# A transformer trunk layer with x, y and both LayerNorms laid out features first

### What does this kernel compute?

```python
def trunk_layer(x, ...):
    mix, new_conv, new_ssm, new_k, new_v = token_mixers(x, ...)   # in-projection, conv, SSD scan, band attention, w_out
    h = layer_norm(DEEPNORM_ALPHA * x + mix, ln1_g, ln1_b)
    y = layer_norm(DEEPNORM_ALPHA * h + swiglu(h, w_gate, w_up, w_down), ln2_g, ln2_b)

def layer_norm(x, g, b):
    mu = mean(x, axis=-1); var = mean(square(x - mu), axis=-1)
    return (x - mu) * rsqrt(var + LN_EPS) * g + b

def swiglu(h, w_gate, w_up, w_down):
    return (silu(h @ w_gate) * (h @ w_up)) @ w_down
```

### What does the change do?

The host hands x in as [tile, 128, 8, 512] (feature on partition, feature block, token) and takes y back that way. hb becomes one buffer [128, 8, 512] per parity. The stages "xt", "ht", "hts", "ha", "ob", "la", "lb", "kvo" and the products "tail" are gone. Out-projection and down product put out features on partitions: the out-projection has 64 products of 128 columns per block where it had 16 of 512, the down product 22 of 512 columns for each of 8 feature blocks where it had 22 of 256 for each of 16 quarters. LayerNorm's sums over features: VectorE and GpSimd fold the 8 feature blocks to one, and a product with a matrix of 1/1024 ("sm" for LayerNorm 1, "tm" for LayerNorm 2) sums over partitions and puts the mean on all of them. LayerNorm 1 is applied in "n1", LayerNorm 2 in "n2" and "n3". The ring has 7 slots, w_down is packed in 11 full pieces, and x in bf16 is loaded straight to xT.

```diff
-NPC, RING = 43, 6
+NPC, RING = 42, 7
+DN_FROM = (0, 6, 11, 17, 22)
...
-    x_d = din("x", [TALL, 1024])
+    x_d = din("x", [LAST, 128, 8, 512])
...
         def projections(t):
+            u = t - 1
+            n1 = [("n1", u, c) for c in range(8)]
+            tail_of = [("oa", u, 3), ("os", u, 3)]
+            last2 = [("tm", t - 2, 0)], [("tv", t - 2, 0)]
...
+            if t == NT:
+                return tail_of + last2[0] + last2[1] + [("sm", u, 0), ("sv", u, 0)] + n1
+            out = [("kvh", t, 0), ("q", t, 0)] + tail_of + [("q", t, 1)] + last2[0] + [("k", t, 0)] + last2[1]
+            out += [("v", t, 0), ("dt", t, 0), ("hal", t, 0)]
+            out += [("sm", u, 0), ("sv", u, 0)]
...
+            for i in range(4):
+                out += [("x", t, i)] + n1[2 * i:2 * i + 2]
...
+            for i in range(11 if t > 1 else 0):
+                gu.append(("gu", t - 1, i))
+                if t > 2:
+                    gu += [("n2", t - 2, c) for c in range(8)[2 * i:2 * i + 2]]
+                    gu += [("n3", t - 2, c) for c in range(8)[2 * i - 2:2 * i]] if i else []
...
-                ORDER += dn[:16]
-                ends = {(3, 0): [("la", 0)], (3, 1): [("la", 1), ("lb", 0)], (2, 2): [("lb", 1)], (3, 2): [("la", 2)],
-                        (2, 3): [("lb", 2)], (3, 3): [("la", 3), ("lb", 3)]}
-                for dq, b in ((2, 0), (2, 1), (3, 0), (3, 1), (2, 2), (3, 2), (2, 3), (3, 3)):
-                    u = 2 * (4 * dq + b)
-                    ORDER += dn[u:u + 2] + [(st, LAST, bb) for st, bb in ends.get((dq, b), [])]
+                ORDER += dn + [("tm", LAST, 0), ("tv", LAST, 0)]
+                for c in range(0, 8, 2):
+                    ORDER += [("n2", LAST, c), ("n2", LAST, c + 1), ("n3", LAST, c), ("n3", LAST, c + 1)]
...
         def pool_program():
...
+                elif st == "dn" and i % 4 == 3 and i > 3:
...
+                        fold(run[:, 0, :], y[:, 0, :] if c == 1 else run[:, 0, :], y[:, c, :], pool_run, n + 1)
+                        e.wait_ge(act_sq2, 8 * (t - 1) + c + 1)
+                        fold(run[:, 1, :], run[:, 1, :], sq2[:], pool_run, n + 2)
+                elif st == "n2" and not (t == LAST and i % 2):
+                    y = hb[t % 2][:, i, :]
+                    e.wait_ge(act_rstd2, t)
+                    e.tensor_tensor(out=y, in0=y, in1=mean2, op=ALU.subtract).then_inc(pool_n2, 1)
+                    e.wait_ge(pool_n2, N2[(t, i)] - 1)
+                    e.tensor_tensor(out=y, in0=y, in1=rstd2, op=ALU.mult).then_inc(pool_n2, 1)
...
         def pe_program():
...
-                    for dh in range(2):
+                    for c in range(8):
                         for kc in range(8):
-                            m = e.matmul(bank(k + dh), mix[par][:, kc, :], wout[:, kc, dh * 512:(dh + 1) * 512],
+                            m = e.matmul(pair(k)[:, cols(c)], wout[:, kc, cols(c)], mix[par][:, kc, :],
                                          start=kc == 0, stop=kc == 7)
                     m.then_inc(pe_oa, 1)
-                elif st == "ht":
-                    if i == 0:
-                        e.wait_ge(act_n1, no("ob", t, 3))
-                    rot["ht"] += 1
-                    pt = bank(claim([4 + rot["ht"] % 4], ("ht", t, i)))
-                    for b in range(4):
-                        m = e.transpose(pt[:, cols(b)], hb[t % 2][b][:, cols(i)], ident_f)
-                    m.then_inc(pe_ht, 1)
...
+                elif st == "sm":
+                    k = two(("sm", t, i), 0, True)
...
+                        e.matmul(bank(k), mean_r, ss1[:, 0, :].bitcast(F32R), start=True, stop=True)
+                        e.matmul(bank(k + 1), mean_r, ss1[:, 1, :].bitcast(F32R), start=True, stop=True).then_inc(pe_sm, 1)
...
                             for kc in range(8):
+                                if j == 0 and up == 0:
+                                    e.wait_ge(act_n1, no("n1", t, kc) - no("n1", t, 0) + 8 * (t - 1) + 1)
                                 m = e.matmul(pt, sl[:, kc, cols(jj)], hT[:, kc, :], start=kc == 0, stop=kc == 7)
...
+                    for f in range(DN_FROM[part], DN_FROM[part + 1]):
+                        w, k = P_D + (22 * c + f) // 16, (22 * c + f) % 16
+                        if k == 0:
+                            piece_here(e, t, w)
+                        m = e.matmul(pt, slot_f[slot_of(t, w)][:, k, :], act_b[:, f, :], start=f == 0, stop=f == 21)
...
         def act_program():
...
+                elif st == "dn" and i % 4 == 3:
+                    c = i // 4
+                    e.wait_ge(*EV[("dn", t, c)])
...
+                    elif c > 1:
+                        e.wait_ge(pool_run, 14 * (t - 1) + 2 * (c - 1))
...
         def dve_program():
...
+                elif st == "n1" and t:
+                    h, k = hb[t % 2][:, i, :], BK[("sm", t, 0)]
+                    e.tensor_tensor(out=h, in0=h, in1=bank(k), op=ALU.subtract).then_inc(dve_n1, 1)
...
+                    e.scalar_tensor_tensor(out=h, in0=h, scalar=ag1[:, i:i + 1], in1=bank(k + 1), op0=ALU.mult,
+                                           op1=ALU.mult).then_inc(dve_n1, 1)
```

More of the change, by code:

```diff
@@ L11 @@
 AF = mybir.ActivationFunctionType
+AX = mybir.AxisListType
 ALU = mybir.AluOpType
@@ L172, in build @@
         rrs = [sb(f"rrs{i}", [128, 2]) for i in range(2)]
[L174 to L194, removed]
+        sq = sb("sq", [128, 1024])
+        sq2 = sb("sq2", [128, 512])
+        ss1 = sb("ss1", [128, 2, 512])
+        ss2 = sb("ss2", [128, 2, 512])
+        run = sb("run", [128, 2, 512])
+        mean2, rstd2 = run[:, 0, :], run[:, 1, :]
+        mean_w = sb("mean_w", [128, 128])
+        ag1 = sb("ag1", [128, 8])
+        ab1 = sb("ab1", [128, 8])
+        tails = [sb(f"tail{j}", [128, 8, 3]) for j in range(2)]
+        early = hb[0][:].rearrange("p c t -> p (c t)")
+        decay_e = early[:, 0:1024].rearrange("p (h l) -> p h l", h=8)
+        MT_e = [early[:, 1024 + 512 * i:1536 + 512 * i].bitcast(BF16).rearrange("p (h l) -> p h l", h=8)
+                for i in range(2)]
         def ix(t, b):
@@ L301, in mixer_slots @@
                 steps.pop()
-            for k in range(len(blocks) + 3):
-                s_ = []
+            for k in range(len(blocks) + 2):
+                s_ = [("sm", 0, 0), ("sv", 0, 0), ("n1", 0, 0)] if t == 1 and k == 3 else []
                 for st, lag, half in steps:
@@ L335, in first_projections @@
             return out
[L337 to L341, removed]
+        ORDER = [("w0", 0, 0)]
         for t in range(1, NT + 1):
[L343 to L361, removed]
+            ORDER += first_projections() if t == 1 else projections(t)
+            if t < NT - 1:
+                ORDER.append(("xb", t + 1, 0))
             conv = []
@@ L366, in build @@
                     conv += [("cs", t, c - 1)] if c else []
-            gu = [("gu", t - 1, i) for i in range(11)] if t > 1 else []
-            if t == 2:
[L370 to L376, removed]
+            gu = []
+            for i in range(11 if t > 1 else 0):
[3 more added lines that the diff above has]
+                    gu += [("n3", t - 2, c) for c in range(8)[2 * i - 2:2 * i]] if i else []
+            ORDER += interleave(gu, conv) if gu else conv
+            dn = [("dn", t - 1, i) for i in range(32)] if t > 1 else []
+            if t == 2:
+                for c in range(8):
+                    dn.insert(dn.index(("dn", 1, min(4 * c + 4, 31))) + 1, ("dns", 1, c))
             before_stage = {"dtb": 3, "ya": 1, "oa": 1, "pv": 1, "mt": 3}
-            xts = [("xt", t + 1, c) for c in range(4)] if t > 1 and t + 1 < NT else []
             if t < NT:
                 ms = mixer_slots(t)
-                main = sum(ms[:-2], [])
-                end = ms[-2] + ms[-1]
+                main = sum(ms[:-1], [])
+                end = ms[-1]
                 first = main.pop([item[0] for item in main].index("sc"))
@@ L438, in build @@
                 XN[(t, c)] = n
+        N1, n = {}, 0
+        for st, t, i in ORDER:
+            if st == "n1":
+                n += 2 if t else 4
+                N1[(t, i)] = n
+        roots_before, n = {}, 0
+        for st, t, i in ORDER:
+            n += st == "sv"
+            if st == "os":
+                roots_before[(t, i)] = n
+        N2, n = {}, [0, 0]
+        for st, t, i in ORDER:
+            if st == "n2":
+                j = t == LAST and i % 2
+                n[j] += 2
+                N2[(t, i)] = n[j]
         LOADS, load_no = [], {}
         for it in range(1, NT + 1):
-            for t, ws in ((it, {1: FIRST, 2: SECOND}.get(it, range(P_G))), (it - 1, range(P_G, NPC))):
+            for t, ws in ((it, {1: FIRST, 2: SECOND}.get(it, STEADY)), (it - 1, range(P_G, NPC))):
                 if 1 <= t < NT:
@@ L451, in cast_here, with ends_in @@
             return t == 1 and w not in AHEAD
+        def ends_in(w):
+            last = min(16 * (w - P_D) + 15, 175)
```

(91 more changed lines are left out.)

597 lines of the change are left out of this document (284 added, 313 removed).

### What does the profiler show before the change?

How to read it: one execution, slowest core, us unless ns; L and a number is a source line. 1 busy time by engine, 2 the same in 40 slices (tenths; PEclk the granted TensorE clock), 3 DMA queues, 4 the chain that set the end, 5 groups by cost and what they waited for, 6 DMA issues and landing times.

```text
span 1688.6 us, 32081 instructions; the slowest of 8 cores (1677.9 to 1688.6 us)
## 1 busy us (share of the span) xinstructions
PE 1560.1 (92%) x11058; PEld 954.5 (57%) x11058; DVE 978.6 (58%) x1502; ACT 598.9 (35%) x974; POOL 485.8 (29%) x506
## 2 busy tenths in 40 slices
PE   2779799899999999999999999999999999997996
PEld 2544455577446754576446754576446754575455
DVE  1468456484666747485656647485656637485214
ACT  1466332333333433344333433344333433344110
POOL 0101133112920155012900164012900165013803
PEclk9889899999999999999999999999999999999998
DMA  9888479854663255623663345623663345512642
GB/s 223 157 178 130 90 152 216 183 116 160 193 191 101 100 174 164 180 79 130 198 194 87 115 159 173 169 86 122 195 192 90 109 155 163 168 70 82 200 132 105
DMA packets 69766, 248.23 MB, mean 147 GB/s; under 512 B 8246, under 2 KB 8630, under 8 KB 69148
## 3 DMA queue, kind: packets, MB, share of 16 engines
q1 hardware_dynamic: 55376, 196.86, 36.2%
q0 software_dynamic: 13936, 48.78, 15.7%
q10 hardware_dynamic: 300, 0.55, 0.1%
HBM read 244.64 MB, written 39.87 MB: 168 GB/s over the span
## 4 chain that ended last, share of the span: by engine, by line
PE 83%; DVE 6%; issue 4%; DMA 3%; ACT 2%; POOL 1%; ACTq 1%; SPq 0%; DVEq 0%; POOLq 0%
PE bank L952 36%; PE bank L984 16%; PE bank L767 8%; PE bank L922 6%; PE bank L754 3%; PE bank L931 2%; DMA sb_cf<-cf 2%; PE bank L852 1%; DMA sb_slot<-wp 1%; PE bank L837 1%; PE bank L841 1%; PE bank L796 1%; PE bank L872 1%; DVE sb_l_st L1213 1%; PE bank L783 1%
## 5 line engine op out<-in xcount | busy, mean ns | idle before, releaser
L952 PE MATMUL bank<-sb_hT,sb_slot 128*128 128x512 bf16 x2816 | 610.7, 379 | 2.3 <-DVE sb_hT L1427 1.4
L952 PEld LDWEIGHTS bank<-sb_hT,sb_slot 128*128 128x128 bf16 x2816 | 274.7, 98 | 332.1 <-issue 3.0
L984 PE MATMUL bank<-sb_slot,sb_act 128*128 128x256 bf16 x2816 | 332.5, 274 | 12.3 <-DMA sb_slot<-wp 5.6
L984 PEld LDWEIGHTS bank<-sb_slot,sb_act 128*128 128x128 bf16 x2816 | 272.6, 98 | 59.3 <-issue 20.2
L1447 DVE TENSOR_TENSOR sb_act<-sb_sgf,bank 128x512 bf16<-128x512 f32 x176 | 118.2, 683 | 260.9 <-PE bank L952 254.6
L1282 DVE SCALAR_TENSOR_TENSOR sb_F<-sb_pre,sb_cf,sb_F 128x512 f32<-128x512 bf16 x192 | 248.1, 1292 | 16.9 <-ACT sb_F L1078 3.3
L1179 ACT ACTIVATE sb_sgf<-bank 128x512 f32<-128x512 f32 x176 | 105.1, 597 | 403.6 <-PE bank L952 360.7
L593 POOL TENSOR_TENSOR sb_hb<-sb_hb,sb_cf 128x1024 f32<-128x1024 f32 x61 | 152.1, 2494 | 25.7 <-ACT sb_hb L1190 25.1
L767 PE MATMUL bank<-sb_xT,sb_slot 128*128 128x512 bf16 x704 | 158.4, 382 | 0.0
L595 POOL TENSOR_TENSOR sb_hb<-sb_hb,sb_cf 128x1024 f32<-128x1024 f32 x61 | 151.9, 2490 | 8.7
L645 POOL TENSOR_SCALAR sb_rms<-sb_rss 128x2 f32<-128x2 f32 x33 | 6.3, 190 | 412.3 <-ACT sb_gn L1151 412.3
(11 more groups left out here) (233 smaller groups left out, 1843.9 us busy)
## 6 DMA issues: line engine op xcount, KB each, us to landing
sb_slot<-wscr SPq DMA_DIRECT2D x286, 512.0 KB, 4.4
sb_hb<-x SPq DMA_DIRECT2D x32, 512.0 KB, 10.0
y<-sb_hb POOLq DMA_DIRECT2D x32, 512.0 KB, 3.8
sb_slot<-wp POOLq DMA_DIRECT2D x26, 512.0 KB, 9.7
wscr<-sb_slot SPq DMA_DIRECT2D x26, 512.0 KB, 8.0
sb_slot<-wscr SPq DMA_DIRECT2D x28, 384.0 KB, 6.0
sb_hT<-x POOLq DMA_DIRECT2D x28, 256.0 KB, 9.5
wscr<-wp POOLq DMA_DIRECT2D x13, 512.0 KB, 12.9
```

Source lines behind the costliest of these rows:

```text
L952: m = e.matmul(pt, sl[:, kc, cols(jj)], hT[:, kc, :], start=kc == 0, stop=kc == 7)
L984: m = e.matmul(pt[:, 0:256], act_b[:, f, cols(b)], w_, start=f == 0, stop=f == 21)
```

### How long did it take before?

| what | value |
|---|---|
| time before, median of 3 (lowest to highest) | 1689.91 us (1689.67 to 1691.1) |
| the profiled execution: span of its slowest core | 1688.6 us |
| spans of its 8 cores | 1677.9 to 1688.6 us |
| granted TensorE clock of the slowest core, mean | 0.982 |
| TensorE (PE) busy | 1560.1 us, 92% |
| VectorE (DVE) busy | 978.6 us, 58% |
| ScalarE (ACT) busy | 598.9 us, 35% |
| GpSimd (POOL) busy | 485.8 us, 29% |
| gate and up products, 128x512 bf16, x2816 | 610.7 us |
| TensorE product in F32R of 128x512, x66 | 25.9 us |
| GpSimd TENSOR_TENSOR on 128x1024 f32, mean of one | 2494 ns |
| VectorE TENSOR_TENSOR PSUM to SBUF, 128x512, mean of one | 683 to 692 ns |

### What happened to the run time?

New time over old: 1.0191, so slower.

The kernel became slower: 1723.07 us, median of 5 runs, where the kernel before took 1690.27 us on the same chips; the ratio is 1.0191, 95% interval 1.0176 to 1.0206, so +1.8 to +2.1%.

A forecast was written before the change was run, and what follows sets the result against it. The prediction took TensorE to bound the kernel, busy 1560.1 of 1688.6 us. Work 75 us less plus 13 of waits gave 88; minus 12, 14 and 5 left 57 us less, 1633 us, range 1603 to 1668.

The forecast's parts named there:

- TensorE sheds its transposes: TensorE's stream: transposes of normalized rows, 36.2 us plus up to 14.0 of waits, and of x, 17.5 plus up to 9.2, go.
- The 13 us of waits that were counted as gone: TensorE's waits at the shed transposes: of 23 us, 13 were counted as gone.
- The down product sheds 27 us by having 512 columns in place of 256: Down product: 2816 products at 0.118 us (332.5) become 1408 at 0.217 us (305), 27 us less.
- The out-projection takes 8 us more and the sums with ones 13: TensorE: 2112 out-projection products of 128 columns take 129 us, not 120.6; 32 products with ones at 0.39 us add 13.
- About 15 us of shed work at the start count in the sum: TensorE sheds about 15 us: tile-1 transposes, extra products for the small outputs, half the sample's down product.
- the start is bound by the weights' transfers: Start of the kernel: it stays bound by the transfers of the weights; no size given.
- TensorE's work falls by 75 us: TensorE's whole work sum: 36 + 18 + 15 + 27 - 8 - 13 = 75 us less.
- The last LayerNorm 1 costs 12 us more: Before the last gate products: the new chain needs about 22 us where TensorE idles 9.5, 12 us more.
- The end costs 14 us more: After the last down product: second LayerNorm, sums and store take about 24 us where some 10 follow, 14 more.
- The new folds hold up the mixers by 5 us: Mixers: GpSimd folds of about 1.25 us delay the mixers' reciprocal roots, ScalarE waits; 5 us over the run.
- The strongest way to the other side: 28 mixer blocks: waits on GpSimd folds hold ScalarE and VectorE about 3.5 us a block, giving 1700 us; slower: 0.09.

### Why was the prediction wrong?

Forecast: 1633 us, 57 less. Measured: 1723.07 against 1690.27 us, 33 more. **The main cause**: the change won 19.6 us in the projections between the tiles, by taking the transposes out, and lost more in LayerNorm chains. By stage, the two LayerNorms of the last tile, which no later products cover, cost 9.8 and 22.6 us (less 3.0 in the down product between), and the six steady stretches of token mixers, with the down product's pieces between them, cost 20.7 us, as ScalarE's squares for LayerNorm 2 stand ahead of the copy that the out-projection needs. Each of the two costs alone is nearly as large as the loss: with LayerNorm 2 of the last tile left out the kernel took 1693.24 us, and with ScalarE's squares of six of the eight blocks for LayerNorm 2 left out it took 1694.91 us, where the kernel before took 1692.56 and 1692.08 us beside them. Point by point:

- **TensorE sheds its transposes: right.** They are gone, and the six stretches of projections between tiles fell from 246.1 to 226.5 us. The 13 us of waits that were counted as gone stood ahead of them and went too, but other waits came: TensorE's idle time rose from 128.5 to 192.1 us.
- **The down product sheds 27 us by having 512 columns in place of 256: this step failed.** It shed 5 (332.5 to 327.5). The forecast divided busy time by count, 0.118 us for a 256-column product, and took 0.217 us for the 512-column one from another group. But the down product runs in short pieces (139 before, 131 after), and each piece's busy time is 0.16 to 0.17 us longer than its products' price, since one product takes 274 ns from start to end (381 with 512 columns) and the next starts 110 (217) ns after it: 22.8 us in all before and 22.4 after. In one unbroken run each (of the chain of waits before, of the timeline after), the products cost nearly the same per column:

```profile
1633.49 19.39 PE bank L984 x176
```

```profile
1648.50 38.15 PE L965 MATMUL bank<-sb_act,sb_slot 128*128 128x512 bf16 x176 [1.22 <-DVE sb_act L1480]
```

  That is 0.110 us for 256 columns and 0.217 for 512. The Trainium skill, "TensorE: Matmul & The Clock Gate", section "Wait — 56ns, not 53.3ns?", states columns / 2.4 GHz plus about 2.5 ns from one product to the next. By that page an estimate is 109 and 216 ns, and the traces agree.
- **The out-projection takes 8 us more and the sums with ones 13: about right.** The out-projection takes 12.6 more (120.6 to 133.2), the sums of the prompt tiles 15.1 (4.4 + 3.1 + 4.2 + 3.4). About half of the 12.6 belongs to the late copies: with the squares left out the out-projection took 126.6 us.
- **About 15 us of shed work at the start count in the sum: wrong.** The same forecast said that the start is bound by the weights' transfers, and that part held: up to the first gate product 216.5 us became 215.4. Shed work can't be credited in a stretch that something else bounds. TensorE now waits there up to 21.7 us in one go for a weight piece.
- **TensorE's work falls by 75 us: it fell by 30.2** (1560.1 to 1529.9 busy). Beside the down product, more of the same work was done at half clock: the gate and up group took 618.0 us where it took 610.7, with as many products. Mean clocks of 0.982 and 0.958 mean about 61 us (0.018 x 2 x 1688.6) and 145 us (0.042 x 2 x 1722.0) at the lower level; in the last tile alone the clock stood there for 23.9 us behind the idle stretch of LayerNorm 1, and 31.9 us in the end. The forecast had no term for the clock.
- **The last LayerNorm 1 costs 12 us more: about right, 9.8, in part by luck.** In the windows of the last LayerNorm 1 and gate products TensorE's idle time rose by 8.2 us (8.9 to 17.1) and not by 12; another 5 came from the gate products, 80.9 us busy where they took 76.0, at a granted clock of 0.91. With this LayerNorm left out the stretch fell by 14 us and the kernel took 1710.63 us.
- **The end costs 14 us more: right in kind, mis-sized.** It costs 22.6. The forecast priced four blocks on GpSimd at 2.5 us each; a round takes 5.4 to 6.2 us, since GpSimd, in its order, waits for ScalarE's scaling and issues the store before it begins the next block.
- **The new folds hold up the mixers by 5 us: this step failed most.** The mixer stretches took 20.7 us more, and by the forecast they should have lost the x transposes beside (11.5 us there). With all LayerNorm sums left out of the mixers they take 428.6 us, so the sums cost 34.6 us there (463.2 - 428.6). The holder was named wrongly too. The forecast saw GpSimd's folds in the way of the mixers' own reciprocal roots; GpSimd begins those as early as before (0.16 us behind ScalarE's squares of the mixer, as in the kernel before). What is late is ScalarE's copy of the transposed mixer output, up to 4.0 us, because a square for LayerNorm 2 stands ahead of it and waits for VectorE. Without those squares the stretches lose 24.3 us with GpSimd's folds for LayerNorm 2 still in place; without these folds, with the squares in place, 11.3 us. The idle time brings the clock down as well: 17.1 us at the lower level in these stretches (median over the cores), 0 before the change and 0 without the squares.
- **The strongest way to the other side** was named in kind: in-order waits in the mixers that eat the gain. It was held to be worth 3.5 us a block; what came is 20.7 us in 24 blocks, 0.9 each, and it took the ends together with it to make the kernel slower. The forecast's figure for it, 1700 us, does not follow from its own terms either: 3.5 us in each of 28 blocks are 98 us, which in place of the 5 give about 1726. That this lies near the measured 1723.07 us is chance, since the loss per block was a quarter of it.

### What carries over to other kernels?

An engine that idles long can still be the one that holds the critical one: before a side job (a square, a fold) goes into an engine's order, ask what it will wait for there, and what stands behind it; one 0.63 us square made a 1 us copy 4 us late. A normalization that is spread under the next tile's products in the steady state is fully exposed in the last tile, so price that chain by its rounds with every hand-over and not by the passes alone. And take the cost of a product from a long unbroken run, not from busy time over count, when the kernel issues it in short pieces.

### What did the runs show of the hardware?

VectorE instructions that read two SBUF operands were held for nearly the whole of a GpSimd fold that was already running. In the changed kernel the masked product into sb_pre (128x1024) took 1519 ns on average where it took 1216 before, the scaling into sb_gn 789 where 477, the gating into sb_F 883 where 681; instructions with one operand in PSUM did not change (the residual add after the out-projection: 1221 and 1221 ns). With all LayerNorm sums left out they were back at 1217, 486 and 681 ns. A gating that began 0.29 us into a fold took 1755 ns; the fold ended 1208 ns after the gating's beginning, and 547 ns of the gating followed, of the 681 that it takes alone. The fold took 1497 ns, where one of its size with VectorE idle takes 1270. The Trainium skill, "SBUF — State Buffer", section "Who interferes with whom", states that a VectorE instruction with two SBUF inputs contends with a GpSimd instruction that reads SBUF. The traces agree. It is a real cost here, and not the main one: without GpSimd's folds for LayerNorm 2 the mixer stretches lose 11.3 us, without the squares 24.3.

A VectorE reduction over the strided view of 8 feature blocks (128x1024 to 128x128) took 1961 ns, where a plain product of 128x1024 takes 1216 to 1221. The statistics by the special instructions that it replaced took 2 x 680 + 209 = 1569 ns for as many elements, and gave the variance too.
